# Index scores of four heads at a time, on the four row groups of TensorE's array

**Profile.** How to read it: one execution, slowest core, us unless ns; L and a number is a source line. 1 busy time by engine, 2 the same in 40 slices (tenths; PEclk the granted TensorE clock), 3 DMA queues, 4 the chain that set the end, 5 groups by cost and what they waited for, 6 DMA issues and landing times.

```text
span 2377.9 us, 41523 instructions
## 1 busy us (share of the span) xinstructions
PE 2202.8 (93%) x15519; PEld 1781.8 (75%) x15519; DVE 1793.9 (75%) x2040; ACT 1357.2 (57%) x1513; POOL 565.2 (24%) x466
## 2 busy tenths in 40 slices
PE   6899999859999579999999999999999999999994
PEld 5677887747887467787787787777777778778773
DVE  3699999933423578788788788788778877877886
ACT  4542224754643256666666666667667667667665
POOL 1017785863000011111111111111111211112110
PEclk8779999965999789999999999999999999999997
DMA  5011221020013268799899899899889889889897
GB/s 144 14 45 36 54 52 55 18 81 23 1 30 133 77 241 320 271 339 317 285 333 330 282 328 325 296 325 319 302 307 340 302 302 336 311 296 341 311 376 259
DMA packets 253533, 526.46 MB, mean 221 GB/s; under 512 B 32984, under 2 KB 59736, under 8 KB 253116
## 3 DMA queue, kind: packets, MB, share of 16 engines
q1 hardware_dynamic: 240204, 483.27, 56.5%
q0 software_dynamic: 13264, 42.34, 7.4%
HBM read 490.96 MB, written 35.91 MB: 222 GB/s over the span
## 4 chain that ended last, share of the span: by engine, by line
PE 70%; DMA 10%; DVE 7%; issue 4%; POOL 4%; ACT 3%; SPq 1%; DVEq 0%; ACTq 0%; POOLq 0%
PE ps L1757 13%; PE ps L1759 12%; PE ps L1758 12%; DMA e_raw<-in_w_gate_up_dram 9%; PE ps L1764 8%; PE ps L1425 5%; PE ps L1426 5%; PE ps L1427 5%; PE ps L1630 2%; PE ps L1640 2%; DVE e_wlo L2260 2%; PE ps L1580 2%; PE ps L1769 1%; PE ps L1500 1%; ACT a_p L1231 1%
## 5 line engine op out<-in xcount | busy, mean ns | idle before, releaser
L1308 ACT ACTIVATE e_whi<-e_raw 128x2048 fp32r<-128x2048 f32 x411 | 785.9, 1917 | 423.4 <-PE ps L1759 317.0
L2260 DVE TENSOR_TENSOR e_wlo<-e_raw,e_whi 128x2048 fp32r<-128x2048 f32 x410 | 926.9, 2285 | 68.8 <-ACT e_whi L1308 66.9
L1757 PE MATMUL ps<-e_whi,xh 128*128 128x512 f32 x1088 | 434.5, 399 | 0.0
L1758 PE MATMUL ps<-e_whi,xl 128*128 128x512 f32 x1088 | 424.3, 390 | 0.0
L1759 PE MATMUL ps<-e_wlo,xh 128*128 128x512 f32 x1088 | 424.1, 390 | 0.0
L941 POOL DMA_INDIRECT x_d<-ym,scur x34 | 69.6, 2048 | 867.3 <-ACT ym L1341 846.7
L1757 PEld LDWEIGHTS ps<-e_whi,xh 128*128 128x128 f32 x1088 | 204.2, 188 | 52.6 <-issue 12.7
L1759 PEld LDWEIGHTS ps<-e_wlo,xh 128*128 128x128 f32 x1088 | 204.2, 188 | 44.0
L1757 PE MATMUL ps<-e_whi,ath 128*128 128x512 f32 x544 | 222.3, 409 | 13.6 <-DVE atl L2288 13.6
L1758 PEld LDWEIGHTS ps<-e_whi,xl 128*128 128x128 f32 x1088 | 204.4, 188 | 39.3
L1759 PE MATMUL ps<-e_wlo,ath 128*128 128x512 f32 x544 | 213.8, 393 | 0.0
(11 more groups left out here) (353 smaller groups left out, 3404.1 us busy)
## 6 DMA issues: line engine op xcount, KB each, us to landing
e_raw<-in_w_gate_up_dram SPq DMA_DIRECT2D x275, 1024.0 KB, 6.5
e_raw<-in_w_down_dram SPq DMA_DIRECT2D x136, 1024.0 KB, 11.5
w_raw<-in_w_in_dram SPq DMA_DIRECT2D x20, 512.0 KB, 3.8
xt<-in_x_dram SPq DMA_DIRECT2D x8, 512.0 KB, 6.2
wo_raw<-in_w_out_dram SPq DMA_DIRECT2D x8, 512.0 KB, 7.4
xr<-in_x_dram SPq DMA_DIRECT2D x8, 512.0 KB, 4.2
x_d<-x SPq DMA_DIRECT2D x8, 512.0 KB, 2.6
h_d<-h SPq DMA_DIRECT2D x8, 512.0 KB, 2.9
```

Source lines behind the costliest of these rows:

```text
L1308: nc.scalar.activation(e_whi[:, m % HRING, :], e_raw[:, m % RING, :], ACT.Copy).then_inc(s.e_hi, 1)
L1757: nc.tensor.matmul(dst, a_hi, slot_hi, start=False, stop=False, skip_group_check=True)
L1758: nc.tensor.matmul(dst, a_lo, slot_hi, start=False, stop=False, skip_group_check=True)
L2260: nc.vector.tensor_tensor(e_wlo[:, m % HRING, :], e_raw[:, m % RING, :], e_whi[:, m % HRING, :].bitcast(F32), ALU.subtract).then_inc(s.e_l ...
```

**Starting point.**

| | before |
|---|---|
| median of 3 runs | 2377.69 us (2368.26 to 2377.85) |
| profiled execution | 2379.91 us, span 2377.9 us |
| PE busy / DVE busy / ACT busy, whole span | 93% / 75% / 57% |
| 100 to 110 us (narrow, then wide tiles): PE, DVE, ACT busy | 7.10, 6.67, 8.69 us of 10; TensorE clock 0.50 |
| 120 to 130 us (wide tiles): PE, DVE, ACT busy | 10.00, 9.32, 7.92 us of 10; TensorE clock 0.50 |
| 138 to 150 us (projection 4, gate rows) | PE 12.00, DVE 11.62 us of 12; clock 0.79 |
| 150 to 160 us | PE 4.81, DVE 7.69 us of 10; clock 0.83 |

**Reference program.**

```python
def block(i):
    ...
    idx_score = jnp.einsum('bqh,bqhs->bqs', wib,
                           jax.nn.relu(jnp.einsum('bqhd,bsd->bqhs', qib, ki)))
    idx_score = jnp.where(admissible[None], idx_score.astype(jnp.float32), -jnp.inf)
    _, sel = lax.top_k(idx_score, k_sel)
```

**Patch.** Four heads are issued side by side, one on each group of 32 rows, and TensorE's waits go by four units. Narrow tiles use eight banks, one per unit. In a wide tile unit b of four has the banks b and b+4, half of its columns in each, and the next four units use the same eight banks. The first two gate steps of ScalarE stand ahead of all units, since they read banks 6 and 7, and the other three come behind units 9, 13 and 17. The small transposes go to bank 4, and projection 4 waits for the relu of the last unit.

```diff
         def unit_out(u):
 
-            return ps[:, u % 4, :] if u < 2 * IH else pair(2 * ((u + 2) % 4))
+            i, b = 2 + u // IH, u % 4
+            w = P * (i + 1)
+            if i < 4:
+                return ps[:, u % 8, 0:w].unsqueeze(1)
+            return ps[:, b::4, 0:w // 2]
...
                 if f == FT_SMALL + 1:
+                    gate_step(0)
+                    gate_step(1)
                     act.wait_ge(s.p_iwt, 1)
-                    nc.scalar.activation(iwc, ps[:, 5, 0:NT * IH].rearrange("p (t h) -> p t h", t=NT), ACT.Copy).then_inc(s.a_iwt, 1)
+                    nc.scalar.activation(iwc, ps[:, 4, 0:NT * IH].rearrange("p (t h) -> p t h", t=NT), ACT.Copy).then_inc(s.a_iwt, 1)
...
-                        nc.scalar.activation(rbuf[:, u % 2, 0:w], unit_out(u)[:, 0:w], ACT.Relu).then_inc(s.a_relu, 1)
-                        if u in (3, 6, 9, 12, 15):
-                            gate_step(u // 3 - 1)
+                        k = 1 if i < 4 else 2
+                        nc.scalar.activation(rbuf[:, u % 2, 0:w].rearrange("p (k n) -> p k n", k=k), unit_out(u), ACT.Relu).then_inc(s.a_relu, 1)
+                        if u in (9, 13, 17):
+                            gate_step((u - 1) // 4)
...
                 if f in (4, 5):
-                    pe.wait_ge(s.a_relu, 6 * IH - 7 + f)
+                    pe.wait_ge(s.a_relu, 6 * IH)
...
-            for u in range(0, 6 * IH, 2):
+            for u in range(0, 6 * IH, 4):
                 i, h = 2 + u // IH, u % IH
                 w = P * (i + 1)
-                if u == 2:
+                if u == 4:
                     pe.wait_ge(s.a_ev, 4)
                     for t in range(NT):
-                        m = nc.tensor.transpose(ps[:, 5, t * IH:(t + 1) * IH], iwt[0:IH, t * P:(t + 1) * P], ident[0:IH, 0:IH])
+                        m = nc.tensor.transpose(ps[:, 4, t * IH:(t + 1) * IH], iwt[0:IH, t * P:(t + 1) * P], ident[0:IH, 0:IH])
                     m.then_inc(s.p_iwt, 1)
-                if u == 2 * IH:
                     pe.wait_ge(s.a_iwt, 1)
                     pe.wait_ge(s.a_gate, 2)
-                elif u >= 4:
-                    pe.wait_ge(s.a_relu, u - 2)
+                elif 8 <= u < 16:
+                    pe.wait_ge(s.a_relu, u - 4)
+                elif u >= 16:
+                    pe.wait_ge(s.a_relu, u)
                 if h == 0:
                     pe.wait_ge(s.v_iqlo, i)
-                for a in range(0, w, 512):
-                    b = min(a + 512, w)
+                pieces = 1 if i < 4 else 2
+                n_ = w // pieces
+                for k in range(pieces):
                     for n, (q_, k_) in enumerate(((iq_hi, ik_hi), (iq_hi, ik_lo), (iq_lo, ik_hi))):
-                        for e in range(2):
-                            rows = slice(ID * ((h + e) % 4), ID * ((h + e) % 4) + ID)
-                            m = nc.tensor.matmul(unit_out(u + e)[:, a:b], q_[rows, i % 2, (h + e) // 4, :], k_[rows, a:b],
+                        for e in range(4):
+                            rows = slice(ID * e, ID * e + ID)
+                            dst = ps[:, (u + e) % 8 if i < 4 else 4 * k + e, 0:n_]
+                            m = nc.tensor.matmul(dst, q_[rows, i % 2, h // 4, :], k_[rows, n_ * k:n_ * k + n_],
                                                  start=(n == 0), stop=(n == 2))
-                            if n == 2 and b == w:
+                            if n == 2 and k == pieces - 1:
                                 m.then_inc(s.p_is, 1)
```

**Effect.** The edit cost 0.7% of the run time.

The kernel after the change takes 2390.39 us (median of 7 runs, 2385.73 to 2396.85) against 2377.18 us before (7 runs, 2368.26 to 2377.85): 13.2 us more, a ratio of 1.007 with a 95% interval of 1.005 to 1.009. The profiled execution took 2394.71 us, with a span of 2392.7 us.

A forecast was written before the change was run, and what follows sets the result against it. VectorE was taken to set the pace in the index scores. Eight idle times of 2.4 us (19 us), less 3 and 1 us, leave 15 us; with 1 to 2 us back through the clock, about +13 us: 2390 us, range 2379 to 2397.

The forecast's parts named there:

- VectorE sets the pace, and halving TensorE's columns gives nothing: Index scores: VectorE needs about 1390 ns per head with its gap, ScalarE's relu 1025 ns; TensorE works ahead of both.
- The idle time per four heads: Wide tiles: VectorE idles about 2.4 us at each four heads, eight times, 19 us; 15 us after deductions.
- 3 us of other work that falls into the holes: Wide tiles: masks and low parts fill about 3 us of VectorE's new idle time, taken off the 19 us.
- need about 0.42 us per round whatever the width: Wide tiles, TensorE: four heads take about 0.42 us per round at any width, with weight loads about 0.1 us each.
- 2.8 us had been put for all: Wide tiles, TensorE: six rounds with start and drain take some 2.8 us per four heads.
- The idle time that TensorE's pace caused in the wide tiles before: Index scores before the change: about 1 us of idle time from TensorE's pace, taken off the new idle time.
- The moved gate steps: Gate steps moved ahead of the scores: they delay the first score by about 1 us and save as much later.
- Projection 4 was to end inside the gate work: Behind the scores: projection 4 must wait for the last relu but still ends inside the 14 us of gate work.
- TensorE's shorter rest was to give 1 to 2 us back through the clock: Behind projection 4: TensorE rests less, which may return 1 to 2 us through the clock.
- The strongest way to no change: Wide tiles: TensorE gets 2.4 GHz, each four heads take 1.3 us less, eight times 10 us; kernel ends at 2380 us.

**Why the prediction was right, and where a step of it was not.**

**Main cause.** The kernel became 13.2 us slower (2390.39 against 2377.18 us) because in the wide tiles (640 to 1024 columns) four heads fill all eight PSUM banks, which hold TensorE's results until ScalarE's relu has read them: TensorE may start the next four only when the relu of the last has read its banks, and neither ScalarE nor VectorE has enough left to do until they are ready. VectorE, which sets the pace, waited 16.5 us in these tiles against 1.8 us before. The number that shows it: with two heads at a time as before, and only the wait set by four units, the kernel took 2391.09 us, 1.0058 times the kernel before; with the rest of the change but the wide tiles put back it took 2379.09 us, 1.0007 times. With all waits of the change, but two of three products left out in the wide tiles, it took 2379.89 us.

The Trainium skill says in TensorEngine Tiling (Array Packing), "Gotcha 1: PSUM Pressure", that different row tiles write to different PSUM banks; no run here let two heads share one. It says under "PSUM Bottleneck" that tiling speeds TensorE up but not the emptying of PSUM. This trace agrees: rounds of four heads (one product of 512 columns for each) took 0.43 us as rounds of two had, and the relu of 1024 columns took 1022 ns after the change and 1025 ns before it.

**VectorE sets the pace, and halving TensorE's columns gives nothing** was right. With the narrow tiles by fours and the wide ones as before nothing was gained (2379.09 against 2377.88 us beside it), and one score kept its 1285 ns.

**The idle time per four heads** of a wide tile was forecast as 2.4 us, eight times 19 us, less 3 us of other work that falls into the holes: 16 us left, and 15 us net of 1 us that VectorE waited already. Measured were 16.5 us, 14.7 us more than before. That the full exchange of banks costs this time was the right mechanism. That the total came out so near is in part luck, since terms of it were off and cancelled:

- The step that failed is that four heads "need about 0.42 us per round whatever the width", from a reading of weight loads as one after another, 0.1 us each. Rounds of four heads took 0.27, 0.32, 0.37 and 0.43 us at 320, 384, 448 and 512 columns, so four loads fit into 0.27 us. From TensorE's start to the first relu 2.00, 2.32, 2.65 and 2.96 us passed where 2.8 us had been put for all. The eight handoffs (each from the last relu of four heads to VectorE's first score of the next four) left 14.1 us of idle time instead of 16.
- The 2.4 us were also more than their own parts give. A start to the first relu of 2.8 us and a relu of 0.7 us less 1.3 us of work left make 2.2 us at 640 columns; with 1.0 and 1.75 us they make 2.05 us at 1024 columns: 17 us for eight and not 19. Measured, VectorE had 1.5 to 1.8 us of work left, masks and low parts included.
- The last gate step on ScalarE, a table load of 1.28 us and 1.06 us of work, moved from behind unit 15 to behind unit 17 and so into the first wide tile. It cost VectorE 2.3 us there; the sum had no term for it.
- The idle time that TensorE's pace caused in the wide tiles before was at most 0.2 us and not 1 us; the other 1.6 us stood behind the gate step after unit 15.

**The moved gate steps** were to delay the first score by 1 us and to save as much later. The first score waited 3.5 us instead of 2.1 us, and all waits in the narrow tiles came to 6.3 us instead of 5.7 us. With the gate step in the first wide tile (2.3 us instead of 1.6 us) these waits grew by 1.3 us, where the forecast had a loss and a gain of equal size.

**Projection 4 was to end inside the gate work.** It did, though it waits for the last relu: its last matmul starts before 171 us and the gate chain lets TensorE go on at 173.09 us.

**TensorE's shorter rest was to give 1 to 2 us back through the clock.** From the first of the transposes to projection 5 there were 3.7 us before and 2.0 us after. After a rest of 2.66 us eight transposes took 1.09 us at 2.4 GHz (granted clock 1.00), after one of 5.19 us 1.97 us at 1.2 GHz (0.50): 1.7 us back. With two heads at a time and the wait by four the rest was 7.10 us and the transposes took 1.97 us again, so nothing came back there.

**The strongest way to no change** was that TensorE gets 2.4 GHz in the wide tiles. The granted clock was 0.50 in every stretch from 90 to 160 us. What less time on TensorE would have given was seen in another way: with two of three products left out in the wide tiles, TensorE's part per four heads fell by 1.5 us (from 2.65 to 1.15 us) at 896 columns, where the forecast had taken 1.3 us away to end at 2380 us, and 2379.89 us were measured.

**What to carry to other kernels.**

Packing more heads side by side needs room for the results beside those still being read. Room alone doesn't make it pay: in the narrow tiles eight banks held two groups of four, and nothing was gained, since VectorE set the pace. When a group fills every bank, producer and reader take turns, and each group adds the producer's latency plus the first read to the path, less what the last engine has buffered. So count banks before columns: ask what runs on the slowest engine between the release of the last bank and the first new result, and if its backlog (here 1.5 to 1.8 us) is shorter than that (here 2.8 to 4.1 us), that engine will wait at every group.

An engine that is busy 10.00 of 10 us need not be the limit: here TensorE fell to 3.91 us and the kernel slowed, since VectorE at 9.32 us was the one that mattered.

**What the runs showed of the hardware that had not been expected.**

Weight loads of four row groups do not queue behind one another as read from the rounds of 128 columns: with four heads of 320 columns each round took 0.27 us, its four loads included. That is 0.84 ns per column, as in the rounds of 512 columns (0.43 us), so the columns alone account for it. The Trainium skill says in TensorEngine Tiling (Array Packing), "Key Properties", that different tiles can execute loads and matmuls in parallel, and this trace agrees with it. What holds a round of two heads and 128 columns at 0.11 to 0.21 us was not tried.

Four row groups together brought no higher clock: 0.50 with TensorE busy 3.91 of 10 us after the change, as with 10.00 of 10 us before it, when heads were issued two at a time.
